# Fetching the 1 MB weight blocks of an encoder block as two transfers of 4 KB rows each

## The edit

Every whole block is fetched by two transfers, one for each half of its columns, issued one behind the other: 128 rows of 4 KB each, out of rows that lie 8 KB apart. The `kr` block (512 KB) becomes two transfers of 128 rows of 2 KB. Both transfers add to the slot's semaphore, so a full block now counts 32; the readers wait for the whole block, as before. The three blocks that were already halved stay as they were.

```diff
 def raw_loads(b):
 
-    return 16 * HELD[b]
+    before = [c for c in RING if SLOT[c] == SLOT[b] and HELD[c] <= HELD[b]]
+    return sum(16 if c in HALVED else 32 for c in before)
...
                 if b == KR_BLOCK:
-                    sp.dma_start(raw_at(b)[:, 0:UNIT], kr_block).then_inc(raw_in[s], 16)
+                    for h in range(2):
+                        cols = slice(h * UNIT // 2, (h + 1) * UNIT // 2)
+                        sp.dma_start(raw_at(b)[:, cols], kr_block[:, cols]).then_inc(raw_in[s], 16)
                 elif b in HALVED:
                     for h in range(2):
                         load_half(b, h)
                 else:
-                    sp.dma_start(raw_at(b), stream[SOURCE[b]]).then_inc(raw_in[s], 16)
+                    for h in range(2):
+                        cols = slice(h * UNIT, (h + 1) * UNIT)
+                        sp.dma_start(raw_at(b)[:, cols], stream[SOURCE[b]][:, cols]).then_inc(raw_in[s], 16)
```

## The program it belongs to

```python
u = rmsnorm(h, g_mix[i])
z = u @ w_in[i]                                   # 2048 x 6720
qa, ka, va, cq, ckv, kr, ga, gb = jnp.split(z, SPLITS, axis=-1)
...                                               # two attentions, oa and ob
ya = oa.reshape(b, s, N_HEADS_A * HEAD_DIM_A) @ w_a_out[i]
yb = ob.reshape(b, s, N_HEADS_B * V_DIM_B) @ w_b_out[i]
merged = jax.nn.sigmoid(ga) * ya + jax.nn.sigmoid(gb) * yb
h = h + merged @ w_o[i]
gu = rmsnorm(h, g_ffn[i]) @ w_gate_up[i]          # 2048 x 11264
g_, u_ = gu[..., :D_FF], gu[..., D_FF:]
h = h + (jax.nn.silu(g_) * u_) @ w_down[i]        # 5632 x 2048
e = rmsnorm(p[i] @ w_ple_proj[i], g_ple_post[i])
gate = jax.nn.sigmoid(rmsnorm(h, g_ple[i]) @ w_ple_gate[i])
h = h + gate * e
return rmsnorm(h, g_final)
```

## Baseline

| what | value |
|---|---|
| time, median of 3 | 815.72 us |
| the profiled execution's own time | 820.71 us |
| its span, slowest core | 819.1 us |
| spans of the 8 cores | 810.8 to 819.1 us |
| TensorE busy | 643.0 us (79%) |
| VectorE, ScalarE busy | 134.6 us, 112.6 us |
| read from HBM by this core | 258.01 MB, 316 GB/s over the span |
| packets of its DMA queues | 37332, of which 4272 under 512 B |

### Profiler output for the unedited kernel

The page is one execution under the profiler, slowest core; times in us unless marked ns, Lnnn a source line. Parts: engine busy times, 40 slices in busy tenths (PEclk is TensorE's granted clock), DMA queues, the critical chain, the costliest instruction groups (busy, mean ns, idle before and its releaser), DMA issues.

```text
span 819.1 us, 7994 instructions; the slowest of 8 cores (810.8 to 819.1 us)
## 1 busy us (share of the span) xinstructions
PE 643.0 (79%) x2858; PEld 279.0 (34%) x2858; DVE 134.6 (16%) x211; ACT 112.6 (14%) x179; POOL 11.7 (1%) x17
## 2 busy tenths in 40 slices
PE   3979999999999999997766676666666756566765
PEld 2746555555634673332211121121111211111213
DVE  3924254340221001020020000000000000000103
ACT  4712111110321120020111000000000000000112
POOL 0300000000000000000000000000000000000000
PEclk9999999999999999999999999999999999999998
DMA  8999969899999979999999999999999999999990
GB/s 204 320 338 341 334 212 306 272 308 314 342 345 341 320 271 312 338 338 341 327 332 343 340 339 328 335 341 334 337 342 333 342 336 337 335 337 337 333 329 34
DMA packets 37332, 259.05 MB, mean 316 GB/s; under 512 B 4272, under 2 KB 4528, under 8 KB 6832
## 3 DMA queue, kind: packets, MB, share of 16 engines
q1 hardware_dynamic: 37152, 258.29, 94.3%
q10 hardware_dynamic: 144, 0.26, 0.1%
HBM read 258.01 MB, written 0.52 MB: 316 GB/s over the span
## 4 chain that ended last, share of the span: by engine, by line
SPq 40%; PE 37%; DMA 20%; issue 2%; DVE 1%; ACT 1%; DVEq 0%; ACTq 0%
SPq L434 39%; PE ps L483 17%; DMA raw<-stream 7%; DMA prob_slot<-stream 5%; DMA w_slots<-stream 4%; DMA ckv_t<-stream 4%; PE ps L519 3%; PE ps L521 3%; PE ps L520 3%; PE ps L716 2%; PE ps L690 2%; PE ps L531 1%; PE ps L755 1%; PE ps L670 1%; SPq L386 1%
## 5 line engine op out<-in xcount | busy, mean ns | idle before, releaser
L483 PE MATMUL ps<-raw,h_f 128*64 128x512 f32 x304 | 75.6, 614 | 33.9 <-DMA raw<-stream 33.9
L829 ACT ACTIVATE evac<-ps 128x512 f32<-128x512 f32 x32 | 19.1, 597 | 473.6 <-PE ps L483 473.6
L519 PE MATMUL ps<-xs,w_split 128*128 128x512 f32 x128 | 53.4, 417 | 17.9 <-DVE xs L1130 14.2
L483 PE MATMUL ps<-raw,x_g 128*64 128x512 f32 x280 | 65.3, 600 | 0.9 <-DMA raw<-stream 0.9
L521 PE MATMUL ps<-xs,w_split 128*128 128x512 f32 x128 | 51.8, 404 | 0.0
L520 PE MATMUL ps<-xs,w_split 128*128 128x512 f32 x128 | 51.6, 403 | 0.0
L483 PEld LDWEIGHTS ps<-raw,h_f 128*64 128x64 f32 x304 | 21.2, 138 | 83.2 <-issue 83.1
L1161 DVE TENSOR_TENSOR g_work<-ps,rstd_wo 128x512 f32<-128x512 f32 x11 | 7.6, 692 | 241.3 <-PE ps L497 241.3
L483 PE MATMUL ps<-raw,h_act 128*64 128x512 f32 x128 | 31.0, 601 | 18.0 <-DMA raw<-stream 18.0
L483 PE MATMUL ps<-w_slots,h_f 128*64 128x512 f32 x120 | 30.5, 632 | 12.6 <-DMA w_slots<-stream 12.6
L519 PEld LDWEIGHTS ps<-xs,w_split 128*128 128x128 f32 x128 | 24.7, 193 | 33.2 <-issue 27.9
(11 more groups left out here) (265 smaller groups left out, 665.3 us busy)
## 6 DMA issues: line engine op xcount, KB each, us to landing
raw<-stream SPq DMA_DIRECT2D x111, 1024.0 KB, 24.7
w_slots<-stream SPq DMA_DIRECT2D x30, 1024.0 KB, 33.5
late<-stream SPq DMA_DIRECT2D x20, 1024.0 KB, 34.0
own_slot<-stream SPq DMA_DIRECT2D x16, 1024.0 KB, 26.8
tab<-stream SPq DMA_DIRECT2D x9, 1024.0 KB, 34.1
work<-stream SPq DMA_DIRECT2D x9, 1024.0 KB, 33.7
x<-stream SPq DMA_DIRECT2D x9, 1024.0 KB, 34.1
ckv_t<-stream SPq DMA_DIRECT2D x9, 1024.0 KB, 33.9
```

The source lines that it names most:

```text
L483: last = mm(acc(c)[rows, :], stationary[:, kt, :], weights[:, k * N:(k + 1) * N], start=j == 0, stop=j == units_of(c) - 1)
L519: mm(bank, hi[:, cols], xs[:, kt, 0, :], start=kt == 0, stop=False)
L829: return nc.scalar.activation(o, i, ACT.Copy, scale=scale)
```

## Forecast, written ahead of the run

The weight stream was taken as the bound from 350 to 790 us; issues and a shallower queue were to cost nothing, doubled packets and completions about 3 us, giving 819 us, range 806 to 850.

## Timing with the edit

New time over old: 1.0226, so slower.

The kernel with the change takes 834.2 us, that of before 815.6 us: ratio 1.0226, 95% interval 1.0202 to 1.0251, or 18.6 us slower. The slowest core's span in the profiled execution is 833.1 us (before: 819.1 us); the profiled execution of the kernel before took 820.71 us, 5 us more than its median, so the two traces show only 14 of the 18.6 us.

The account below looks back on a forecast made before the run.

Parts of the forecast that it names:

- a hidden cost: Twice as many packets and completions on the weight stream: hidden if memory sets the rate, likeliest loss about 3 us.
- The bound: Weight stream, 350 to 790 us: DMA engines always busy at 336 GB/s, TensorE busy for 298 of 440 us.
- The issues: One more issue per block: 0.33 us if the queue is free, two far below the 3.1 us per 1 MB.
- The shallower queue: Bound stretch: a queue with half the bytes holds some 17 us of work, above the longest hold of about 8 us.
- The step that failed: Cost of doubled packets and completions in the 440 us bound stretch: hidden behind memory, likeliest loss below 1%, about 3 us.
- the term: Cost of twice as many packets and completions in the bound stretch, put at about 3 us.
- a small loss hide in the middle: From 60 to 350 us TensorE is busy for 288 of 290 us, DMA engines for 0.94: small rate loss would hide.
- The way to the other side: If 4 KB rows run at the start's 289 GB/s, end at about 908 us; quarter effect 839; slower by over 2%: 0.29.

## Afterwards

### Why the time rose by 2.3% where no more than a hidden cost was forecast

**The cause.** The change fetches each block of 1 MB in packets of 4 KB, not 8 KB. A DMA engine spends about 9 ns on every packet beside the time of its bytes: the commonest packet takes 309 ns with 8 KB, 159 ns with 4 KB and 84 ns with 2 KB. From 350 us to the end of the stream, blocks of 1 MB set the pace, and fetching them as 4 KB packets costs 3.177 us per block, not 3.113 us. With 4 KB packets in one transfer, with the completions of before, a block took 3.164 us, so 51 of the 64 ns come from the size of the packets (their own 9 ns would make 72); with 2 KB packets it took 3.321 us. The kernel went from 815.6 to 834.2 us, ratio 1.0226 (1.0202 to 1.0251).

**The bound was named rightly.** The prediction said that the weight stream sets the pace from 350 to 790 us, with the DMA engines always busy at 336 GB/s. After the change they are as busy (1.00) and move 328 GB/s, while TensorE is busy for 294 of these 440 us, 298 before.

**The issues were rightly put aside.** The prediction said that a second issue per block, at 0.33 us, costs nothing. Two issues that find room took 0.81 us after the change, a quarter of a block's 3.1 us.

**The shallower queue was rightly put aside.** The prediction said that a queue with half the bytes would still feed the engines. After the change a transfer lands 15.3 us after its issue, where it was 33.5 us. With the transfers of before held to five blocks on the way, a block landed after 15.4 us, and the kernel took 821.34 us beside 821.03 us (ratio 1.0002, 0.9990 to 1.0014).

**The step that failed.** The prediction put the cost of twice as many packets and completions at about 3 us: "If the rate is set by memory, which eight cores read at once, it is hidden; I put the likeliest loss at below 1% of the 440 us, so about 3 us". Most of it was not hidden. A block took 64 ns more, 2.1%, of the 81 ns that nine more packets and completions of 9 ns ask for. An engine's time per 8 KB was 309 ns and 78 ns of waiting before; after, it was 2 x 159 ns and again 78 ns. If memory alone had set the rate, the waiting should have become shorter as the fixed part grew. That a busy share of 1.00 at 336 GB/s means "memory" was assumed; the share is full whichever part of a packet's time is long. The Trainium skill, page "HBM Reference", section "Specifications (TRN2)", gives about 358 GB/s per core when both cores of a pair read. The traces show 337 GB/s with 8 KB packets, 330 with 4 KB and 316 with 2 KB, all below that share and falling with the size of the packets.

**The size of the term.** It could have been read before the change: a trace that holds 8 KB packets of 309 ns and completions of 9 ns suggests a fixed part, and nine more such parts per block are 81 ns on 3.11 us, 2.6%. The forecast gave 3 us. The 64 ns that were measured make 9 us over the 144 blocks that come after 350 us, and in the profiled executions the stream's last packet landed 12.2 us later (mean of eight cores).

**What stays open.** The prediction let a small loss hide in the middle, from 60 to 350 us, where the engines were busy for 0.94 of the time. Whether it did is not shown: at 350 us the cores had read 108.5 MB before, 107.7 MB after the change and 108.4 MB with the same halves laid in one piece in memory, while the cores of the kernel before differ among themselves by 2 MB. And some 5 of the measured 18.6 us are in no trace, since the profiled execution of the kernel before took 820.71 us and not 815.6 us. The kernel before took 821.0 us on one chip and 815.9 us on another; why is not known, and no execution of 815 us was traced, so what a block takes there is not known.

**The way to the other side was right in direction and wrong in its evidence.** The prediction took the first 28 us, where 4 KB rows ran at 289 GB/s, as a sign that such rows may be slow (908 us, a quarter of the effect 839 us). But 289 GB/s was the lowest of eight cores: with the same transfers the others moved 305 to 339 GB/s in that stretch, and after the change the cores moved 294 to 344. So the stretch says little of 4 KB rows, and that the measured time lies within the range of 806 to 850 us is in part luck. The real signs were in the packets' times.

**The pitch of the rows does not cost the rate.** In the change, the 4 KB rows of a transfer lie 8 KB apart in memory. With each half block in one piece in memory, the stream still ran at 328 to 329 GB/s and its last packet landed 10.4 us later than before, with the change 12.2 us. That kernel took 832.06 us, ratio 1.013 (1.0108 to 1.0152), on the chip where the kernel before took 821.0 us. The change itself was not run on that chip, so whether the pitch costs time elsewhere stays open.

### What to carry to other kernels

In a stretch where the DMA engines are always busy, count packets as well as bytes: per engine and block, the number of packets times the fixed part that the trace shows (9 ns here), and take it as paid until a run shows that waiting gives it back. Keep rows as long as the slot allows: per 1 MB block, 4 KB packets instead of 8 KB cost this stream 2%, 2 KB packets 6.7%. This stream did not need a deep queue: with five blocks of 1 MB on the way it lost nothing (ratio 1.0002).

### What was not expected of the hardware

- Two transfers of 64 rows of 8 KB, in place of one of 128, took the kernel to 1122.78 us (median of four executions; ratio 1.376, 1.367 to 1.386). The cores came apart: from 350 to 790 us core 7 moved 229 GB/s and core 1 338 GB/s, both with engines that were always busy. What is behind it was not tried.
- Two adjoining 4 KB runs in one transfer were fetched as 8 KB packets: 37332 packets and 821.19 us, as the kernel before. A gap of 256 bytes between them in memory gave 4 KB packets (67796 packets in all).
